# A hybrid attention and mixture-of-experts block on one core: one projection unit in rounded passes, and three moves around the last expert

**Profile.** How to read it: one execution, slowest core, us unless ns; L and a number is a source line. 1 busy time by engine, 2 the same in 40 slices (tenths; PEclk the granted TensorE clock), 3 DMA queues, 4 the chain that set the end, 5 groups by cost and what they waited for, 6 DMA issues and landing times.

```text
span 1113.1 us, 13253 instructions
## 1 busy us (share of the span) xinstructions
PE 1051.4 (94%) x5416; PEld 479.8 (43%) x5416; DVE 365.1 (33%) x623; ACT 211.2 (19%) x322; POOL 21.7 (2%) x34
## 2 busy tenths in 40 slices
PE   7999999999997999999999999999999999999987
PEld 6999983333332333333332333333233333333336
DVE  5547756322320222222221222212222222222236
ACT  5346623111110110111110111101011111111036
POOL 1230000000000000000000000000000000000000
PEclk9999999999998999999999999999999999999999
DMA  8675789999999999999999999999999999999991
GB/s 322 231 301 191 300 355 409 429 425 429 436 427 432 433 433 433 429 419 432 431 431 431 431 426 433 429 430 432 433 427 433 427 428 428 427 427 427 428 387 39
DMA packets 29360, 441.18 MB, mean 396 GB/s; under 512 B 3472, under 2 KB 5392, under 8 KB 7312
## 3 DMA queue, kind: packets, MB, share of 16 engines
q1 hardware_dynamic: 28752, 438.99, 93.4%
q10 hardware_dynamic: 576, 1.72, 0.4%
HBM read 438.08 MB, written 2.62 MB: 396 GB/s over the span
## 4 chain that ended last, share of the span: by engine, by line
PE 53%; DMA 42%; DVE 2%; ACT 1%; SPq 1%; issue 1%; ACTq 0%; DVEq 0%
PE ps L725 50%; DMA ring<-in_w_down 34%; DMA ring<-in_w_gate_up 7%; PE ps L984 1%; DMA ring<-in_w_o_pool 1%; PE ps L939 1%; DVE ring_split L1154 1%; DMA ring<-in_x_t 1%; ACT ring_split L490 1%; SPq L304 0%; PE ps L946 0%; DVE sel L1148 0%; PE ps L861 0%; PE ps L820 0%; DVE ring L1167 0%
## 5 line engine op out<-in xcount | busy, mean ns | idle before, releaser
L725 PE MATMUL ps<-ring,xg 128*64 128x512 f32 x2048 | 451.1, 596 | 16.1 <-DMA ring<-in_w_gate_up 16.0
L725 PEld LDWEIGHTS ps<-ring,xg 128*64 128x64 f32 x2048 | 143.5, 137 | 319.8 <-issue 288.4
L725 PE MATMUL ps<-ring,mid 128*64 128x512 f32 x1024 | 232.4, 605 | 24.3 <-DMA ring<-in_w_down 23.4
L1355 DVE TENSOR_TENSOR xg<-ps,consts 128x512 f32<-128x512 f32 x32 | 22.1, 691 | 635.8 <-PE ps L939 635.8
L725 PEld LDWEIGHTS ps<-ring,mid 128*64 128x64 f32 x1024 | 71.3, 139 | 164.3 <-issue 130.0
L597 ACT ACTIVATE gu_sb<-ps 128x1024 f32<-128x1024 f32 x32 | 32.8, 1024 | 463.2 <-PE ps L725 463.2
L1384 DVE TENSOR_TENSOR acc<-acc,ps 128x1024 f32<-128x1024 f32 x62 | 72.6, 1212 | 0.0
L725 PE MATMUL ps<-acc_split,ring_split 128*128 128x256 f32 x384 | 70.3, 284 | 1.8 <-DVE ring L1167 1.8
L725 PEld LDWEIGHTS ps<-acc_split,ring_split 128*128 128x128 f32 x384 | 60.2, 192 | 2.3 <-DVE ring L1167 2.2
L1154 DVE TENSOR_TENSOR ring_split<-ring,ring_split 128x2048 fp32r<-128x2048 f32 x22 | 51.0, 2328 | 30.2 <-ACT ring_split L490 30.2
L725 PE MATMUL ps<-hfn,pick 128*64 128x512 f32 x256 | 60.6, 593 | 0.0
(11 more groups left out here) (171 smaller groups left out, 629.2 us busy)
## 6 DMA issues: line engine op xcount, KB each, us to landing
ring<-in_w_gate_up SPq DMA_DIRECT2D x40, 4096.0 KB, 27.3
ring<-in_w_gate_up SPq DMA_DIRECT2D x40, 2048.0 KB, 29.9
ring<-in_w_down SPq DMA_DIRECT2D x20, 4096.0 KB, 20.8
ring<-in_w_down SPq DMA_DIRECT2D x20, 2048.0 KB, 23.0
ring<-in_w_gate_up SPq DMA_DIRECT2D x16, 1024.0 KB, 9.3
ring<-in_w_in SPq DMA_DIRECT2D x15, 1024.0 KB, 5.3
ring<-in_w_down SPq DMA_DIRECT2D x8, 1024.0 KB, 28.2
ring<-in_w_out SPq DMA_DIRECT2D x4, 1024.0 KB, 4.8
```

Source lines behind the costliest of these rows:

```text
L725: return pe.matmul(o, l, r, start=start, stop=stop, **kw)
L1355: tt(xg[:, h, :, :].rearrange("p (a c) s -> p a c s", a=2), bank(6).rearrange("p (c a s) -> p a c s", c=4, a=2), consts[:, C_FFN:C_FFN + K ...
```

**Old kernel.**

| what | us |
|---|---|
| device time, median of 3 runs (1115.76 to 1120.37) | 1118.62 |
| the profiled execution: its own time / its span | 1114.8 / 1113.1 |
| TensorE busy (94% of the span) | 1051.4 |
| VectorE / ScalarE busy | 365.1 / 211.2 |
| one unit's `hi` on ScalarE / `lo` on VectorE, mean (22 of each) | 1.91 / 2.33 |
| one table load of ScalarE in the end part | 1.28 |
| store of one block of the output, 512 KB, issue to landing | 3.0 |
| DMA over the span: 441.18 MB | mean 396 GB/s |

**Task.**

```python
h = rms_norm(x, norm_mix_g)                          # 256 tokens x 1024
q, k, v, u, g = split(h @ w_in)                      # w_in 1024 x 4096, f32
x = x + (sig(g0) * (attn @ w_o_attn) + sig(g1) * (pooled @ w_o_pool)) @ w_out
hf = rms_norm(x, norm_ffn_g)
for each token's 4 best of 32 experts e, weighted by its gate:
    gu  = hf @ w_gate_up[e] + b_gate_up[e]           # 8 MB of weights
    hid = (clip(gu[1::2]) + 1) * min(gu[0::2], 7) * sigmoid(1.702 * min(gu[0::2], 7))
    x  += gate * (hid @ w_down[e] + b_down[e])       # 4 MB of weights
x = x + sigmoid(rms_norm(x, norm_ple_g) @ w_ple_gate) * (p @ w_ple_proj)
return rms_norm(x, norm_final_g)
```

**Patch.** Four parts. (1) Unit 1 is split as the later units are, and multiplied in three passes, each over the whole unit; the bias matmuls move ahead of chunk 4 of unit 0, the squares are taken beside the scaling and summed by four adds in place of one reduce, and the turn of the rstd row moves behind unit 2. (2) w_down comes in two halves for every expert. (3) Expert 31's `hid` gets a buffer of its own (`y_sb`), and expert 30's scatter moves between units 1 and 2 of expert 31's w_down. (4) Block 0 gets its final root, scale and store between the pieces of block 1, with two more table loads; the first gate chunks run their high pass before the low ones.

```diff
-UNSPLIT = 2
+UNSPLIT = 1
@@ loads
-                n = 4 if e in DN_WHOLE else 2
-                for u in range(0, 4, n):
-                    sp.wait_ge(dn_used, (e - 1) * 4 + u + n)
-                    load_down_row(e, u, n, 16, s_dn[u // 2])
+                for u in (0, 2):
+                    sp.wait_ge(dn_used, (e - 1) * 4 + u + 2)
+                    load_down_row(e, u, 2, 16, s_dn[u // 2])
@@ ScalarE, start
+            hi(1)
             act.wait_ge(sumsq_done, 1)
@@ ScalarE, end
+            sigmoid(0)
+            sigmoid(1)
+            square(0)
+            act.activation(stat(60), stat(0), ACT.Sqrt)
+            square(1)
+            final_root(0)
+            act.activation(stat(62), stat(0), ACT.Sigmoid)
+            sigmoid(2)
+            scale_rows(0)
+            sigmoid(3)
+            square(2)
+            square(3)
+            sigmoid(4)
+            act.activation(stat(60), stat(0), ACT.Sqrt)
+            final_root(1)
+            scale_rows(1)
@@ TensorE, start: unit 0, sum of squares, then
-            for j in range(2):
-                for k in range(KD):
-                    last = mm(bank(1)[:, j * T:(j + 1) * T], ring[:, 1, k * BLOCK + j * P:k * BLOCK + (j + 1) * P],
-                              h_t[:, k, :], k == 0, k == KD - 1)
+            for i, (w, x) in enumerate(((hi_of(1), h_hi), (hi_of(1), h_lo), (lo_of(1), h_hi))):
+                if i == 0:
+                    pe.wait_ge(h_hi_ready, 1)
+                    pe.wait_ge(hi_ready, 1)
+                elif i == 1:
+                    pe.wait_ge(h_lo_ready, 1)
+                else:
+                    wait_lo(pe, 1)
                 for k in range(KD):
+                    for j in range(2):
+                        last = mm(bank(1)[:, j * T:(j + 1) * T], w[:, k * BLOCK + j * P:k * BLOCK + (j + 1) * P],
+                                  x[:, k, :], i == 0 and k == 0 and j == 0, i == 2 and k == KD - 1,
+                                  skip_group_check=True)
@@ TensorE, last expert
-                down(E - 1, 0, 16, 4, s_dn_last, 0)
+                down(E - 1, 0, 16, 4, s_dn_last, 0, hid_end, range(0, 2))
+                if extra is None:
+                    scatter_30()
+                down(E - 1, 0, 16, 4, s_dn_last, 0, hid_end, range(2, 4))
...
-                last_scatter(0, 0)
                 pe.wait_ge(y_ready, E)
                 last_scatter(1, 0)
-                last_scatter(0, 1)
                 last_scatter(1, 1)
@@ VectorE, start
-            dve.tensor_reduce(x_ss, x_sq.rearrange("p c t -> p t c"), AX, ALU.add).then_inc(squares_added, 1)
+            pair(4, 2)
+            chain(tt(x_sq[:, 0:2, :], x_sq[:, 0:2, :], x_sq[:, 4:6, :], ALU.add))
+            tt(x_ss, x_sq[:, 0, :], x_sq[:, 1, :], ALU.add).then_inc(squares_added, 1)
...
+            lo(1)
+            lo(2)
             dve.wait_ge(rms_sqrt, 1)
             dve.reciprocal(row256[:, :], row256[:, :]).then_inc(row_ready, 1)
-            lo(2)
@@ VectorE, last expert
-            swiglu(E - 1, E - 1)
+            dve.wait_ge(scat_done, 2 * (E - 1))
+            swiglu(E - 1, E - 1, hid_end, False)
@@ VectorE, end
+            add_gated(0)
+            add_gated(1)
+            times_g(0)
+            times_g(1)
             dve.wait_ge(fin_sq, 2)
             total(0, 64, 2)
+            final_rstd(0)
+            scale_rows(0)
+            add_gated(2)
+            add_gated(3)
+            times_g(2)
+            times_g(3)
             add_gated(4)
```

More of the change, by code:

```diff
@@ L57 @@
 GU_WHOLE = range(6, 26)
-DN_WHOLE = range(5, 25)
 RING = 22
@@ L173, in block_kernel @@
         fg_bc = ring[:, 10, 0:1024]
+        hid_end = y_sb[:, :]
         y_end = (ring[:, 21, 0:512], ring[:, 20, 1024:1536])
@@ L214, in block_kernel @@
         dve_chain, dve_tail_chain, pool_chain = sem("dve_chain"), sem("dve_tail_chain"), sem("pool_chain")
-        squared, squares_added = sem("squared"), sem("squares_added")
+        squared = [sem(f"squared{i}") for i in range(2)]
+        squares_added = sem("squares_added")
         sumsq_done = sem("sumsq_done")
@@ L473, in _ @@
                                scale=consts[:, C_MIX + c:C_MIX + c + 1]).then_inc(h_ready[0], 1)
-            for c in range(0, KD, 2):
-                act.activation(x_sq[:, c, :], x_raw[:, c, :], ACT.Square).then_inc(squared, 1)
+                if c != 4:
+                    for cc in (4, 6) if c == 6 else (c,):
+                        act.activation(x_sq[:, cc, :], x_raw[:, cc, :], ACT.Square).then_inc(squared[0], 1)
             act.wait_ge(h_ready[0], KD // 2)
@@ L493, in _ @@
             act.activation(row256[:, :], bank(4)[:, 0:T], ACT.Sqrt, bias=stat(0), scale=1.0 / D).then_inc(rms_sqrt, 1)
-            for u in range(UNSPLIT, 10):
+            for u in range(2, 10):
                 hi(u)
-                if u == UNSPLIT + 1:
+                if u == 3:
                     act.wait_ge(bias_mm, 1)
@@ L702, in square, with final_root, scale_rows @@
                 act.activation(junk[:, b, cols], acc[:, b, cols], ACT.Square, accum_out=stat(64 + piece)).then_inc(fin_sq, 1)
[L703 to L713, removed]
+            def final_root(b):
                 act.wait_ge(fin_sum, b + 1)
                 act.activation(stat(72 + b), stat(74 + b), ACT.Sqrt, bias=stat(0), scale=1.0 / D).then_inc(fin_sqrt, 1)
-            for b in range(TB):
+            def scale_rows(b):
                 act.wait_ge(fin_rstd, b + 1)
@@ L733, in _ @@
             for k in range(KD):
+                if k == 4:
+                    pe.wait_ge(s_relb, 32)
+                    for h in range(HEADS):
+                        r = slice(h % 4 * BUCKETS, (h % 4 + 1) * BUCKETS)
+                        last = mm(bank(BIAS_BANKS[h % 4])[:, h // 4 * T:(h // 4 + 1) * T],
+                                  relb[r, h:h + 1].to_broadcast([BUCKETS, P]), onehot[r, :], True, True)
+                    last.then_inc(bias_mm, 1)
                 if k in (0, 2, 4):
@@ L768, in columns_unit @@
                 return last.then_inc(unit_used, 1)
-            pe.wait_ge(h_lo_ready, 1)
             for u, b in ((2, 2), (3, 3), (4, 6), (5, 7)):
@@ L775, in _ @@
                 columns_unit(u, b)
+                if u == 2:
+                    pe.wait_ge(row_ready, 1)
+                    for t in range(TB):
+                        last = pe.transpose(bank(4)[:, t * P:(t + 1) * P], row256[:, t * P:(t + 1) * P], ident[:, :])
+                    last.then_inc(row_turned, 1)
             pe.wait_ge(col_ready, 1)
@@ L961, in gate_up, with down @@
                     last.then_inc(gu_used, 1)
-            def down(n, scattered, landed, first=16, arrivals=s_dn, to=7):
+            def down(n, scattered, landed, first=16, arrivals=s_dn, to=7, rows=hid, units=range(4)):
                 pe.wait_ge(hid_ready, n + 1)
                 wait_pos(pe, added, 2 * scattered)
-                hid4 = hid.rearrange("p (b q a s) -> p b q a s", b=2, q=2, a=2)
-                for u in range(4):
+                hid4 = rows.rearrange("p (b q a s) -> p b q a s", b=2, q=2, a=2)
+                for u in units:
                     if u % (4 // len(arrivals)) == 0:
@@ L1002, in gu_counts, with dn_counts @@
                 return (it * 16 + 32, late, it * 16 + 32, late)
-            def dn_counts(e, missed, whole=False):
-                return (e * 16 + 32, 0 if whole else e * 16 + 32 - 16 * missed)
+            def dn_counts(e):
+                return (e * 16 + 32, e * 16 + 32)
             pe.wait_ge(norm_ready, 2)
@@ L1048, in pe_step @@
                 scatter(e - 1, e, e + 2)
-            pe_step(1, 1, gu_counts(0, 0), dn_counts(0, 0))
+            pe_step(1, 1, gu_counts(0, 0), dn_counts(0))
             for first, last, whole in ((1, 3, False), (3, 13, True)):
@@ L1052, in _ @@
                     for h in range(2):
-                        pe_step(2 * it + h, h, gu_counts(it, 0, whole), dn_counts(2 * it + h - 1, 0, whole))
+                        pe_step(2 * it + h, h, gu_counts(it, 0, whole), dn_counts(2 * it + h - 1))
             for e in range(26, E - 2):
-                pe_step(e, e % 2, gu_counts(e // 2, 10), dn_counts(e - 1, 20), proj=e == PROJ_STEP)
+                pe_step(e, e % 2, gu_counts(e // 2, 10), dn_counts(e - 1), proj=e == PROJ_STEP)
             def last_scatter(i, b):
@@ L1062, in last_scatter, with scatter_30 @@
                         last.then_inc(last_scat, 1)
+            def scatter_30():
+                pe.wait_ge(sel_ready, E)
+                pe.wait_ge(y_ready, E - 1)
+                pe.wait_ge(added, 2 * (E - 1))
+                last_scatter(0, 0)
+                last_scatter(0, 1)
             def turn_x2(b):
@@ L1066, in turn_x2, with gate_pass, gate_high, gate_low @@
                     turn_x(b, range(4 * half, 4 * half + 4))
+            def gate_pass(piece, k, i):
+                b, cols = PIECES[piece]
+                w, x = ((wpg_hi, hp_hi), (wpg_hi, hp_lo), (wpg_lo, hp_hi))[i]
```

(82 more changed lines are left out.)

**Forecast.** In-order TensorE bounds the start, full DMA engines the experts from about 175 us, TensorE then a ScalarE-VectorE ping-pong the end. Sum: -3 + 1.5 - 0.7 = -2.2, from 1118.6 to 1116.4 us; range 1111.5 to 1120.5.

**Outcome.** Change in run time: -0.37%.

The changed kernel takes 1113.65 us (median of 12 runs, 1111.84 to 1115.3) against 1118.01 us before (12 runs of the same comparison, 1115.76 to 1120.37): ratio 0.9963, 95% interval 0.9954 to 0.9972, so 4.1 us off by the ratio and 4.4 by the medians. The prediction was 1116.4 us. The profiled execution took 1113.8 us, its span is 1111.4 us; that is only 1.7 us under the span shown for the kernel before, because that one execution, 1114.8 us, was faster than every timed run of its kernel.

A forecast was written before the change was run, and what follows sets the result against it.

The forecast's parts named there:

- the halves: w_down of 20 more experts in two transfers: no gain from landing earlier, a lower DMA rate, some 1.5 us lost.
- The start: Units 0 to 2, before the experts: unit 2 begins 3.5 us earlier, 3 us of it shifting the whole full DMA stream.
- Full: Experts' loads from about 175 us: DMA engines at share 1.00, 430 GB/s, set the pace, so landing earlier gains nothing.
- the bias matmuls go into idle time: TensorE around unit 0: the moved bias matmuls fill idle time, part of unit 2 beginning 3.5 us earlier.
- the waits for the split parts: Unit 1: its three passes wait for its hi (1.91 us) and lo (2.33 us), the last pass ending near 20.6 us.
- The last expert: Behind the last w_down: half of 3.70 us of scatters moves forward, the 0.6 us copy of y is exposed; 0.7 us gained.
- The end: Final steps and stores: two 1.28 us table loads against one 512 KB store instead of two at the end; zero in sum.
- the 1 us that should remain: Final steps: of about 2 us by which table loads delay a sigmoid, 1 us was expected to remain.

**Why the prediction had the side and half the size.**

The forecast was 2.2 us off, 1116.4 us; measured were 4.4 us off, 1113.65, inside its range. Its largest error was a sign: it booked w_down in halves as a cost of 1.5 us, and the halves are a gain, 0.9 to 1.6 us by the runs. The start erred the other way, priced at 3 us where 1.1 to 1.8 were measured, so part of the error cancelled, and that is luck. The main cause of the measured outcome is several small gains of which none is half: by the medians, undoing the halves alone costs 1.6 us, undoing the new start 1.3 us, the moved scatter with its gate order 0.45 us, the early store 0.3 us. These sum to 3.65 of the 4.4 us; by the intervals each carries about 1.6 us of uncertainty, so none is told from zero by its own run alone. Read from stretches of the traces, the same parts are 1.2, 1.8, 0.3 and 0.6 us, 3.9 in all.

- *The halves* were said to gain nothing, since the DMA engines stay full, and to cost 1.5 us by their rate (its own figures, a third of 1% of 580 us, make 1.8). The second half of that was right: with halves two experts are 29.23 us apart, with whole rows 29.14, which is 1.8 us over 20 experts. The first failed. "Full" was read from windows of 94 to 245 us, and windows of 5 us show a hole: where the order of the loads changes, with whole rows in the otherwise changed kernel, SyncE waited until 476.77 us for TensorE to use all four units, with the next loads behind it, and the rate fell to 203 GB/s from 475 to 480 us, 3.6 us lost over 10 us. With halves the issue came at 465.49 us and the rate was 419 GB/s. Halves for only the four experts beside the two changes of order measured 1112.93 us, as fast as halves for all twenty (1113.65), and whole rows for all 1115.26. Put into the kernel before alone, halves took 1116.43 us against 1118.06. Each of these differences is near the edge of its noise; they agree in sign, and from 350 to 935 us all four traces with halves throughout are shorter (584.6 to 585.1 us) than both with whole rows (585.4 and 586.5). The Trainium skill (DMA: Bandwidth & Descriptors, "Anatomy of one DMA — SWDGE (gpsimd) path") says that the DMA engines do not wait on semaphores, and that the wait is the issuing sequencer's, ahead of dispatch. The trace agrees, here for SyncE: the issue at 476.77 us follows the product that ended at 476.72.
- *Why the trace before hid it.* How deep the hole is depends on the product that SyncE waits for. It took 7.09 us in the profiled execution of the kernel before, which lost 1.0 us there, and 8.78 us in the trace that lost 3.6, whose granted clock was 0.79 from 470 to 475 us, after a wait of 2.63 us. In the two traces with whole rows five of the six w_down products between 380 and 640 us that came behind a wait of 2.6 us took 8.4 to 8.8 us, and those behind a shorter wait 7.09. Slow and fast ones mostly alternate, so the depth seems a matter of which of them falls on the change of order. That profiled execution was faster than all timed runs of its kernel. How often the slow product falls on this place cannot be counted from the runs, which list only their mean granted clock: 0.988 to 0.993 with whole rows, 0.993 to 0.995 with halves throughout.
- *The start* was priced at 3.5 us there and 3 us at the end. Unit 2 began 1.3 to 2.9 us earlier in five traces and the experts 1.1 to 2.6 us, 1.8 us in the mean, so most of what was gained did reach the experts; undoing it cost 1.3 us by the medians, 1.1 by the ratios. The step that failed is "the bias matmuls go into idle time", and with it the waits for the split parts as what sets the start. In the kernel before (timeline) TensorE ran unit 0 without a wait and had 0.90 us of idle time behind it; in the changed kernel (chain of waits) it works from 5.33 us on without any:
```profile
5.46 8.86 PE L725 MATMUL ps<-ring 128*128 128x256 f32 x32 [5.46 <-DMA ring<-in_w_in]
15.22 0.70 PE L725 MATMUL ps<-sel,ones 128*128 128x256 f32 x2 [0.90 <-DVE sel L1148]
```
```profile
5.33 23.12 PE ps L737 x146
```
  TensorE was not idle during unit 0: it was working slowly. Its first records are 634 ns long, the later ones of the same shape 379 ns, as the tile view of the changed kernel shows for 5.4 to 11.6 us and for 12.8 to 16.5 us (minimum/median/maximum):
```profile
L737 PE MATMUL ps<-ring x16: 379/634/765, 5.3 to 11.4; 128*128 128x256 f32 x16
```
```profile
L737 PE MATMUL ps<-ring x16: 379/379/483, 12.8 to 16.1; 128*128 128x256 f32 x16
```
  So the 1.15 us of bias matmuls delayed chunk 4 of unit 0 by as much as they had cost behind it, and the slow spell, whose end lay near 9 us in one trace and 11 us in another, now shows in the start of unit 2 (21.3 to 22.9 us by its first `mid_split` record). Before, the wait for the reduce covered it: 24.1 to 24.3 us in three traces. The Trainium skill (TensorE: Matmul & The Clock Gate, "What's actually happening") says that the array starts throttled, at 1.2 GHz, and that activity releases it. The durations point that way, though they are 1.7 times as long and not twice; the granted clock stands at 1.00 in this stretch of the trace, so the clock itself is not shown.
- *The last expert* was priced at 0.7 us, for expert 30's scatter moved forward. From the last wait for w_gate_up to the first turn of `acc` the profiled execution before takes 25.7 us and the one after 25.0, which looks right, but the former holds a wait of 0.47 us for the last transfer. Where TensorE waits for no transfer of w_down, two traces with the old order take 25.2 us and three with the new one 25.0: 0.2 us. Where it does wait, two more with the new order take 25.7 and 26.3. The term was too large. The gate order adds 0.1 us (33.0 against 32.9 us from the turn to the end); undoing both together measured 0.45 us slower, not told from zero.
- *The end* was priced at zero: the two added table loads put a sigmoid about 2 us later, of which 1 us remains, against a shorter store. From the first turn of `acc` to that sigmoid it takes 21.3 us with the old end in the otherwise changed kernel and 23.0 us in the changed kernel, so the delay was as priced. The step that failed is the 1 us that should remain: the last scaling on ScalarE ends 29.7 and 29.8 us behind that turn. The wait for the last store fell from 3.0 us before to 2.3 after, and from the first turn to the end of the span it takes 33.5 to 33.6 us in three traces with the old end, 32.9 to 33.0 in five with the new one. By the runs the early store is worth 0.3 us, which is not told from zero.

Two things stay open. Whole rows landed 1.6 us later than halves at the first DMA wait of expert 5 (351.38 against 349.79 us, with the same start), while the kernel before had them 1.0 us earlier than its own version with halves (350.90 and 351.89). And from the wait near 935 us to the last one near 1053 us, where every kernel loads w_down in halves, the eight traces take 117.4 (the kernel before) to 119.0 us (the changed kernel 118.6). No part of the change explains either, and no run was made on them.

**What to carry to other kernels.**

A DMA share of 1.00 over hundreds of microseconds does not say that the queue never runs dry: cut the stretch into windows of a few microseconds, above all where the program changes the order of its loads, and look at what the issuing engine waits for there. A transfer that waits for a whole buffer to be used need not be split everywhere: here four of twenty experts were enough. Before work is moved into a gap of TensorE, see that the gap is there, and read the length of the records: unit 0 took 8.86 us before, where the same number of matmuls took 7.17 us later, without a wait in it. And take a part's size from several traces: two executions showed 0.7 us at the last expert, where traces without a wait show 0.2.

**What the runs showed of the hardware.**

With the DMA engines full, one more transfer per expert of 12 MB cost 0.09 us (29.23 against 29.14 us). TensorE's first records, from 5.3 us on, ran 1.7 times as long as later ones of the same shape (634 against 379 ns) at a granted clock that the trace gives as 1.00, and the end of that spell moved by about 2 us between executions (near 9 us in the kernel before, near 11 in the changed one). The mean granted clock of a run does not rank the kernels: the version with halves for four experts, as fast as any, has 0.991 to 0.993, below the 0.993 to 0.995 of the others with halves.
